# First projections of a two-layer decoder trunk moved into the stages ahead of them, and the set-up reordered

### What is the reference?

```python
def rms_norm(x, w):
    xf = x.astype(jnp.float32)
    y = xf * lax.rsqrt(jnp.mean(xf * xf, axis=-1, keepdims=True) + EPS)
    return (y * w.astype(jnp.float32)).astype(x.dtype)

def reference(x, p, positions, ...):
    for l in range(DEPTH):                       # DEPTH = 2
        h = rms_norm(x, norm_pre[l])             # x: (8, 2048, 1024)
        u = h @ w_in[l]                          # 1024 -> 7328
        (a_q, a_k, a_v, a_z, b_q, b_kv, b_kr, b_z,
         c_q, c_k, c_v, c_z, g) = jnp.split(u, split_points, axis=-1)
        oa = diff_attention(a_q, a_k, a_v, lam, rel_bias)     # 4 heads, causal, bias table
        ob = mla_attention(...)                               # 8 heads, causal, rotary part
        oc = sliding_window_attention(c_q, c_k, c_v, sw_sinks[l], rel_bias)  # 8 heads, window 128
        gates = jax.nn.sigmoid(g).reshape(B, S, N_BRANCHES, D_MODEL)
        y = (gates[:, :, 0] * ((oa * jax.nn.silu(a_z)) @ w_br_a[l])
             + gates[:, :, 1] * ((ob * jax.nn.silu(b_z)) @ w_br_b[l])
             + gates[:, :, 2] * ((oc * jax.nn.silu(c_z)) @ w_br_c[l]))
        x = x + rms_norm(y @ w_out[l], norm_post[l])
        x = x + jax.nn.sigmoid(x @ w_ple_gate[l]) * (p[l] @ w_ple_proj[l])
    return x
```

### Which lines change?

In the set-up the weights of the first two units are loaded ahead of all else, the other early weights once the first 12 tiles are transposed. The normed tiles get eight buffers in place of four, x is waited for by pairs of tiles in place of fours, and all 16 tiles are normed ahead of the bias tables. The rounding of each table to bf16 moves from VectorE to ScalarE, and the tables get four buffers. The first head is projected in four blocks of 512 rows (a query and a key unit each, in PSUM banks 0 to 3): in the set-up three blocks ahead of the third bias matmul and one behind the last; in layer 0's output stage one block behind the small projection of the last tile, one after the last tile's gate matmuls, and two at the end. The barrier of the set-up no longer waits for the store of the window biases; the first unit that overwrites their place does. `project` and `finish` are moved out of the attention functions, otherwise as they were.

```diff
--- before.py
+++ after.py
...
-FIRST = [("aq", 0, i) for i in range(4)] + [("ak", 0, i) for i in range(4)]
+FIRST = [(nm, 0, i) for i in range(4) for nm in ("aq", "ak")]
...
-    Thk = f32(12, 256); gpre0 = f32(D_)
+    f32(12, 256); gpre0 = f32(D_)
...
-    hn0 += [b16(D_), b16(D_)]
+    hn0 += [b16(D_) for _ in range(6)]
+    tb0 += [f32(256), f32(256)]
+    Thk = f32(12, 256)
...
+    def unit_bank(u):
+
+        return UPOS[u] % 4 if UPOS[u] < 8 else 6 + UPOS[u] % 2
+
+    def unit_ahead(u):
+
+        pos = UPOS[u]
+        return ALLU[pos - 4] if 4 <= pos < 8 else ALLU[pos - 2] if pos >= 10 else None
+
...
         pe.wait_ge(s_scr.h, s_scr.at("thk"))
         for hd in range(12):
+            if hd == 2:
+                pe.wait_ge(s_setv.h, s_setv.at("tv"))
+                for tb in range(3):
+                    first_units(pe, 0, tb)
             if hd >= 2:
                 pe.wait_ge(s_bc.h, s_bc.at(hd - 2, "read"))
             pe.matmul(PS(6 + hd % 2)[:, 0:256], Jsb, Thk[:, hd, :], start=True, stop=True).then_inc(s_bm.h, s_bm.mark(hd))
+        first_units(pe, 0, 3)
         stage_end(pe, "pe")
         for l in range(NL):
             pe_attention(pe, l)
                     v_tile(t + 3)
...
                 if t + 1 < NT:
                     p_tile(t + 1)
+                if l + 1 < NL and t >= NT - 2:
+                    if t == NT - 2:
+                        pe.wait_ge(s_t1.h, s_t1.at(l, NT - 1))
+                    first_units(pe, l + 1, t - (NT - 2))
+            if l + 1 < NL:
+                first_units(pe, l + 1, 2)
+                first_units(pe, l + 1, 3)
             stage_end(pe, "pe")
...
+    def project(pe, l, u):
+
+        pos = UPOS[u]
+        b = unit_bank(u)
+        kind = u[0]
+        if unit_ahead(u) is not None:
+            pe.wait_ge(s_ev.h, s_ev.at(l, unit_ahead(u)))
+        ring = ring_key(u)
+        if ring is not None and u[-1] == 0:
+            slot = RING.index(ring) % NRING
+            pe.wait_ge(s_wr[slot].h, s_wr[slot].at(l, ring))
+        if kind in ("aq", "ak", "ck", "cq"):
...
+    def first_units(pe, l, tb):
+
+        for t in range(4 * tb, 4 * tb + 4):
+            if l == 0:
+                pe.wait_ge(s_h0[t % 8].h, s_h0[t % 8].at(t))
+            else:
+                pe.wait_ge(s_hT[t % 2].h, s_hT[t % 2].at(l, t))
+        for nm in ("aq", "ak"):
+            project(pe, l, (nm, 0, tb))
...
-        for u in FIRST:
-            project(u)
...
+    def first_finished(act, l, tb):
+        for nm in ("aq", "ak"):
+            finish(act, l, (nm, 0, tb))
...
-        for u in FIRST:
-            finish(u)
...
         for t in range(NT):
-            if t == 2:
+            if t == 6:
                 act.wait_ge(s_scr.h, s_scr.at("t"))
                 act.dma_start(out=Thk, in_=AP(scr_d, 0, [[1, 128], [383, 12], [1, 256]])).then_inc(s_scr.h, s_scr.mark("thk", by=16))
-            act.wait_ge(s_xl[t // 4].h, s_xl[t // 4].at("first", t // 4))
+            act.wait_ge(s_x0[t // 2].h, s_x0[t // 2].at(t // 2))
             if t > 0:
                 act.wait_ge(s_sq.h, s_sq.n)
             act.activation(out=junk0, in_=xall[t], func=AF.Square, accum_out=stat[:, t:t + 1]).then_inc(s_sq.h, s_sq.mark("x", t))
+        def first_part(hd):
+            act.wait_ge(s_bc.h, s_bc.at(hd, "read"))
+            if hd < 4:
+                ins = act.activation(out=bA[:, 0, hd, :], in_=tb0[hd % 4], func=AF.Identity, bias=cbias[:, hd:hd + 1])
+            else:
+                ins = act.activation(out=bC0[:, 0, hd - 4, :], in_=tb0[hd % 4], func=AF.Copy)
+            ins.then_inc(s_bh.h, s_bh.mark(hd))
+
+        first_finished(act, 0, 0)
+        first_finished(act, 0, 1)
+        for hd in range(2):
+            first_part(hd)
+        first_finished(act, 0, 2)
+        for hd in range(2, 12):
+            first_part(hd)
+        first_finished(act, 0, 3)
         stage_end(act, "act")
...
                 if l + 1 < NL:
+                    if t == NT - 1:
+                        first_finished(act, l + 1, 0)
                     act.wait_ge(s_pf.h, s_pf.at(l, t))
                     if t > 0:
                         act.wait_ge(s_xq.h, s_xq.at(l, t - 1))
                     if t >= 2:
                         act.wait_ge(s_vr.h, s_vr.at(l, t - 1))
                     act.activation(out=yj[2], in_=xt[t % 6], func=AF.Square, accum_out=stat[:, 2 + t % 2:3 + t % 2]).then_inc(s_xq.h, s_xq.mark(l, t))
+            if l + 1 < NL:
+                for tb in range(1, 4):
+                    first_finished(act, l + 1, tb)
             stage_end(act, "act")
 
...
-        def tables(hd):
-
-            c = tb0[hd % 2]
+        def read_table(hd):
+
             dve.wait_ge(s_bm.h, s_bm.at(hd))
-            if hd >= 2:
-                lo_done(dve, hd - 2)
-            dve.scalar_tensor_tensor(out=c, in0=PS(6 + hd % 2)[:, 0:256], scalar=-1.0, in1=maskAC[:, 0 if hd < 4 else 1, :],
+            if hd >= 4:
+                lo_done(dve, hd - 4)
+            dve.scalar_tensor_tensor(out=tb0[hd % 4], in0=PS(6 + hd % 2)[:, 0:256], scalar=-1.0, in1=maskAC[:, 0 if hd < 4 else 1, :],
                                      op0=ALU.mult, op1=ALU.add).then_inc(s_bc.h, s_bc.mark(hd, "read"))
-            dve.wait_ge(s_bc.h, s_bc.n)
-            if hd < 4:
-                dve.tensor_scalar(out=c, in0=c, scalar1=cbias[:, hd:hd + 1], scalar2=None, op0=ALU.add).then_inc(s_bc.h, s_bc.mark(hd, "far"))
-                dve.wait_ge(s_bc.h, s_bc.n)
-                hi, lo = bA[:, 0, hd, :], bA[:, 1, hd, :]
-            else:
-                hi, lo = bC0[:, 0, hd - 4, :], bC0[:, 1, hd - 4, :]
-            dve.tensor_copy(out=hi, in_=c).then_inc(s_bc.h, s_bc.mark(hd, "hi"))
-            dve.wait_ge(s_bc.h, s_bc.n)
-            if hd < 4:
-                dve.tensor_tensor(out=lo, in0=c, in1=hi, op=ALU.subtract).then_inc(s_bc.h, s_bc.mark(hd, "lo"))
-
+
+        def second_part(hd):
+            dve.wait_ge(s_bc.h, s_bc.at(hd, "read"))
+            dve.wait_ge(s_bh.h, s_bh.at(hd))
+            dve.scalar_tensor_tensor(out=bA[:, 1, hd, :], in0=tb0[hd % 4], scalar=cbias[:, hd:hd + 1], in1=bA[:, 0, hd, :],
+                                     op0=ALU.add, op1=ALU.subtract).then_inc(s_bc.h, s_bc.mark(hd, "lo"))
 
         for g in range(4):
-            if g == 2:
-                for hd in range(4):
-                    tables(hd)
             if g == 0:
                 dve.wait_ge(s_row.h, s_row.at("gpre0"))
             dve.wait_ge(s_r0.h, s_r0.at(g))
             for t in range(4 * g, 4 * g + 4):
-                if t >= 4:
-                    dve.wait_ge(s_h0[t % 4].h, s_h0[t % 4].at(t - 4))
-                dve.scalar_tensor_tensor(out=hn0[t % 4], in0=xall[t], scalar=stat[:, 16 + t:17 + t], in1=gpre0,
+                if t >= 8:
+                    dve.wait_ge(s_h0[t % 8].h, s_h0[t % 8].at(t - 8))
+                dve.scalar_tensor_tensor(out=hn0[t % 8], in0=xall[t], scalar=stat[:, 16 + t:17 + t], in1=gpre0,
                                          op0=ALU.mult, op1=ALU.mult).then_inc(s_hn.h, s_hn.mark(0, t))
-        for hd in range(4, 12):
-            tables(hd)
+        for hd in range(12):
+            read_table(hd)
+            if 1 <= hd <= 4:
+                second_part(hd - 1)
         dve.tensor_copy(out=maskB, in_=maskAC[:, 0, 128:256])
         stage_end(dve, "dve")
...
     def pool_program(pool):
+        ring_load(pool, 0, 0)
+        ring_load(pool, 0, 1)
         for g in range(4):
             pool.wait_ge(s_sq.h, s_sq.at("x", 4 * g + 3))
             pool.wait_ge(s_r0.h, s_r0.n)
                                ).then_inc(s_ps.h, s_ps.mark())
             pool.wait_ge(s_ps.h, s_ps.n)
             pool_rsqrt(pool, stat[:, 16 + 4 * g:20 + 4 * g], 4, s_r0, g)
-            if g == 1:
-                ring_load(pool, 0, 0)
-                ring_load(pool, 0, 1)
+        pool.wait_ge(s_h0[3].h, s_h0[3].at(11))
         second_loads(pool, 0)
         for hd in range(4, 12):
-            pool.wait_ge(s_bc.h, s_bc.at(hd, "hi"))
-            pool.tensor_tensor(out=bC0[:, 1, hd - 4, :], in0=tb0[hd % 2], in1=bC0[:, 0, hd - 4, :], op=ALU.subtract
+            pool.wait_ge(s_bh.h, s_bh.at(hd))
+            pool.tensor_tensor(out=bC0[:, 1, hd - 4, :], in0=tb0[hd % 4], in1=bC0[:, 0, hd - 4, :], op=ALU.subtract
                                ).then_inc(s_bl.h, s_bl.mark(hd))
         stage_end(pool, "pool")
...
         for t in range(NT):
             sp.dma_start(out=xall[t], in_=x_d.ap()[t * 128:(t + 1) * 128, :]
-                         ).then_inc(s_xl[t // 4].h, s_xl[t // 4].mark("first", t // 4, by=16))
+                         ).then_inc(s_x0[t // 2].h, s_x0[t // 2].mark(t // 2, by=16))
         rows(sp, 0)
         for t in range(NT):
             sp.wait_ge(s_hn.h, s_hn.at(0, t))
-            sp.dma_start_transpose(out=hT[:, :, t * 128:(t + 1) * 128], in_=hn0[t % 4]).then_inc(s_h0[t % 4].h, s_h0[t % 4].mark(t, by=16))
```

(155 more changed lines are left out.)

1 line of the change is left out of this document (removed).

### Where does the old version spend its time?

The page is one execution under the profiler, slowest core; times in us unless marked ns, Lnnn a source line. Parts: engine busy times, 40 slices in busy tenths (PEclk is TensorE's granted clock), DMA queues, the critical chain, the costliest instruction groups (busy, mean ns, idle before and its releaser), DMA issues.

```text
span 2583.0 us, 50788 instructions; the slowest of 8 cores (2560.2 to 2583.0 us)
## 1 busy us (share of the span) xinstructions
PE 2129.6 (82%) x15114; PEld 1131.2 (44%) x15114; DVE 1341.4 (52%) x3010; ACT 1346.6 (52%) x2942; POOL 1079.6 (42%) x1930
## 2 busy tenths in 40 slices
PE   1678998776779889998977789887776897999898
PEld 0244555453454334443333555554544532444343
DVE  3346666677644632223562566666676455222265
ACT  3266776677756612223334677676777664222243
POOL 3133645644451035543561546365524401455343
PEclk9999998798889989998779999997969998999999
DMA  9748987789979866644954687878998787367144
GB/s 219 116 84 122 148 139 142 127 149 164 153 118 134 144 78 61 71 51 107 181 151 80 96 144 126 142 143 141 158 166 157 116 145 122 38 78 82 56 140 143
DMA packets 970948, 318.52 MB, mean 123 GB/s; under 512 B 925580, under 2 KB 954680, under 8 KB 970296
## 3 DMA queue, kind: packets, MB, share of 16 engines
q1 hardware_dynamic: 828432, 264.52, 54.2%
q0 software_dynamic: 140672, 49.16, 18.4%
q10 hardware_dynamic: 1576, 1.59, 0.3%
HBM read 137.81 MB, written 25.18 MB: 63 GB/s over the span
## 4 chain that ended last, share of the span: by engine, by line
PE 56%; DVE 9%; issue 9%; SPq 9%; DMA 6%; POOL 6%; ACT 4%; DVEq 0%; POOLq 0%; ACTq 0%
PE ps L596 13%; PE ps L603 6%; PE ps L670 5%; DMA arena<-arena 5%; SPq L1645 5%; DVE arena L1099 5%; PE ps L642 4%; PE ps L615 4%; PE ps L787 3%; PE ps L683 3%; PE ps L818 2%; PE ps L742 2%; PE ps L676 2%; PE ps L690 2%; ACT arena L945 1%
## 5 line engine op out<-in xcount | busy, mean ns | idle before, releaser
L1099 DVE TENSOR_SCALAR_CACHE_REDUCE arena<-ps 128x1024 f32<-128x1024 f32 (+7 forms) x512 | 494.6, 987 | 349.6 <-PE ps L794 87.7
L787 PE MATMUL ps<-arena 96*128 96x512 bf16 (+1 forms) x960 | 295.2, 382 | 100.9 <-DVE arena L1099 93.1
L596 PE MATMUL ps<-arena 128*128 128x512 bf16 x1536 | 366.0, 381 | 14.7 <-SPq L568 14.7
L951 ACT ACTIVATE arena<-arena 128x1152 bf16<-128x1152 f32 (+15 forms) x256 | 306.5, 1198 | 124.0 <-DMA arena<-arena 80.3
L945 ACT ACTIVATE arena<-arena 128x1152 bf16<-128x1152 f32 (+15 forms) x256 | 305.6, 1197 | 81.6 <-DVE arena L1099 77.2
L1278 DVE SCALAR_TENSOR_TENSOR arena<-arena,ps 128x512 f32<-128x512 f32 x192 | 132.0, 687 | 383.7 <-ACT arena L1002 380.6
L1002 ACT ACTIVATE arena<-ps 128x512 f32<-128x512 f32 x192 | 114.6, 597 | 414.3 <-PE ps L603 414.3
L1099 DVE TENSOR_SCALAR_CACHE_REDUCE arena<-ps,arena 128x128 f32<-128x128 f32 (+7 forms) x256 | 206.1, 816 | 167.7 <-PE ps L794 63.2
L1427 POOL TENSOR_TENSOR arena<-arena 128x512 f32<-128x512 f32 x96 | 121.9, 1270 | 303.0 <-ACT arena L890 302.6
L683 PE MATMUL ps<-arena 128*128 128x256 bf16 x1536 | 197.3, 286 | 51.1 <-DMA arena<-w_in 26.2
L596 PEld LDWEIGHTS ps<-arena 128*128 128x128 bf16 x1536 | 150.8, 98 | 197.6 <-issue 18.3
(11 more groups left out here) (190 smaller groups left out, 3621.2 us busy)
## 6 DMA issues: line engine op xcount, KB each, us to landing
arena<-w_in POOLq DMA_DIRECT2D x68, 256.0 KB, 7.1
arena<-x SPq DMA_DIRECT2D x32, 512.0 KB, 11.7
arena<-arena SPq DMA_TRANSPOSE x716, 3.8
x_scr<-arena SPq DMA_DIRECT2D x16, 512.0 KB, 3.4
arena<-x_scr SPq DMA_DIRECT2D x16, 512.0 KB, 4.1
out<-arena SPq DMA_DIRECT2D x16, 512.0 KB, 3.2
u_scr<-arena SPq DMA_DIRECT2D x14, 512.0 KB, 3.4
arena<-u_scr SPq DMA_DIRECT2D x14, 512.0 KB, 6.8
```

Of the source, the lines that this page charges most:

```text
L596: pe.matmul(PS(pg), WG[wb][:, kc, br, :], hT[:, kc, tb * 512:(tb + 1) * 512], start=kc == 0, stop=kc == 7)
L787: mm = pe.matmul(ps[:, 0:b - a], q, kr[hd % 2][p0:p0 + K, a:b], start=True, stop=True)
L951: act.activation(out=PB[slot4(n)][:, 0:N], in_=SB[s_slots(n)[0]][:, 0:N], func=AF.Exp, scale=-1.0, bias=mn[:, 4 * (n % 4) + last:4 * (n % ...
L1099: dve.tensor_scalar(out=buf[:, c0:c0 + w], in0=PSP((pair + 2 * p) % 4)[:, 0:w], scalar1=0.0, scalar2=start, op0=ALU.add, op1=ALU.min, accu ...
```

### How long did it take before?

| | before |
|---|---|
| timed executions, us | 2576.78, 2650.34 (median), 2793.96 |
| profiled execution, us | 2584.59 |
| its span, slowest core, us | 2583.0 (all cores: 2560.2 to 2583.0) |
| granted TensorE clock, slowest core | 0.919 |
| TensorE busy | 2129.6 us (82%) |
| VectorE, ScalarE, GpSimd busy | 52%, 52%, 42% |
| granted clock at 30 to 60, 60 to 96, 96 to 112 us | 1.00, 0.95, 0.90 |
| granted clock at 1316 to 1366, 1366 to 1382 us | 0.73, 0.91 |

### What was predicted before the run?

Set-up and the end of layer 0's output stage were taken as bound by serial chains across engines, TensorE mostly idle. Gains of 24 and 6 us, 30 off some 2580, gave 2550 us, range 2520 to 2605.

### Faster or slower?

Change in run time: -1.2%.

The changed kernel is faster by 1.2%: the ratio of its time to that of the kernel before is 0.9878, with a 95% interval of 0.9842 to 0.9913, or some 31 us of 2580. Executions in which one half of the chip's cores ran slower at a lower granted clock, whatever the kernel, are left out of every ratio here; without them the changed kernel took 2551.3 and 2546.26 us and the kernel before 2576.78, 2578.91 and 2579.63 (the medians over all five executions of each are 2673.06 and 2579.63; the 2650.34 in the table ahead of the change is the median of the first three). The profiled execution took 2551.3 us, with a span of 2549.5 us.

A forecast was written before the change was run, and what follows sets the result against it.

The forecast's parts named there:

- 24 in the set-up: Set-up of layer 0: its end, with the first head projected, comes at 87 us instead of 111.4, 24 us gained.
- 6 in the output stage: Layer 0's output stage: 12 us could be gained, less 4 to 6 us of push-back of the last tile; net 6 us.
- The 2550: Whole kernel: the predicted time of 2550 us, 30 us off some 2580.
- The range's upper end of 2605: Whole kernel: predicted range 2520 to 2605 us, given since timed executions scatter upward, to 2793.96.
- The end of the set-up: Layer 0's set-up: over at 87 us with the first head projected, instead of 111.4.
- normed by about 60 and transposed by about 75: Set-up: with eight buffers and no bias work between the norms, all rows normed by about 60 us, transposed by about 75.
- the ten bias tables at 11 us: Set-up: ten heads' bias tables still follow the third block, about 11 us at 1.09 us a head, then the fourth block.
- a collision of the weights loaded first with x and the transposes: Set-up, slower case: first-loaded weights hold back x and transposes, later loads delay value tiles, clock falls further: about 2600 us.
- the earlier norms and the store off the path: Set-up: norms done by about 60 us, and the window-bias store, 3.90 us on the chain, leaves the path.
- the charge of 4 to 6 us for the first block: Layer 0's output stage: the first block stands ahead of the last tile's gate matmuls, pushing that tile's chain back 4 to 6 us.
- the 12 us of three blocks: End of layer 0's output stage: four blocks of 4 us go, the last still follows the last transpose, so 12 us could be gained.
- the 4 that were put for it: Fourth block of projections: a quarter of 15.6, or 4 us; in the output stage it still follows the last transpose.

### Why was the prediction right, and where its steps were off?

**The main cause.** The kernel gained because 15.6 us of projections at the start of each layer, which had run alone behind a barrier, now run while TensorE would wait anyway. With the set-up's new order kept and the projection alone put back behind its barrier, the first score matmul of layer 0, with which its attention starts, moved from 91.8 to 109.8 us, 18.0 of the 21.9 us won there, and the ratio to before went from 0.9878 (0.9842 to 0.9913) to 0.9936 (0.9913 to 0.996). With the output stage's part alone put back, the stretch from that stage's first matmul to layer 1's first score matmul grew on cores 4 to 7 from between 183.2 and 185.4 us to between 193.9 and 194.9. The new order of loads, norms, tables and store by itself is worth 3.9 us as it stands; how that splits among the buffers, the tables and the store no run isolates.

**The 18.0 us hold only with the late loads.** With GpSimd's weight loads for the attention stage issued early in both kernels, from 53 to 60 us on by core, moving the projection into the set-up brought 9.9 us (from 106.9 to 97.0). The difference of 8.1 us is what the late loads cost the kernel whose projection waits behind the barrier (2.9) and what they win for the one that has it in the set-up (5.2). So the 21.9 us are not a sum of fixed parts.

**The sum.** A gain of 30 us off 2580 was forecast, 24 in the set-up and 6 in the output stage; it came to some 31 us (ratio 0.9878), 22 and 8 to 9. The 2550 lies between the 2546.26 and 2551.3 us that the changed kernel took. That it is nearer than its terms is luck, for two errors of 2 to 3 us go opposite ways. The range's upper end of 2605 was put there for upward scatter, which it does not cover: three of the five executions took 2673 to 2768 us, as single ones of the kernel before took 2650 and 2794.

**The end of the set-up was put 4 us too early (87 for 90.7, the end of the fourth block in the median of cores).** All rows were to be normed by about 60 and transposed by about 75, with the fourth block behind the ten bias tables at 11 us. On the profiled core the norms ended at 64.5, and the last transpose, issued at 69.95, landed at 85.0; the fourth block waited for it and not for the tables, which took 7.0 us of TensorE (71.4 to 78.4) and ended on VectorE at 79. So the tables were put 4 us too dear, and the transposes 10 us too early. With the weight loads that GpSimd issues from 68.2 on moved behind the last transpose, that one landed in 3.1 us and the wait was gone, so the loads caused it. The Trainium skill, DMA: Bandwidth & Descriptors, section SWDGE vs HWDGE vs iDMA, states that each DMA engine takes turns between the queues of software-made and hardware-made transfers. The trace agrees in so far as both kinds advanced together: the two slow transposes landed at 80.6 and 85.0, between GpSimd's loads at 80.3, 84.8 and 89.3; whether it is the turns or the order of completion that holds a transpose, no run here shows. The prediction named a collision of the weights loaded first with x and the transposes, as the way to a slower kernel; that the loads behind them would meet the last transposes it left out.

**The credit was given to the wrong part.** The prediction counted the earlier norms and the store off the path as gains. But with the projection behind the barrier these moved the first score matmul by 3.9 us alone: the drain with which GpSimd reports at the barrier ended at 94.1 us on the profiled core, with the landing of loads issued at 72 to 74, where the barrier of before fell at about 95.5. With these loads issued early the order is worth 6.8 us and not more, since they then slow the transposes. In the changed kernel the projection fills the time until the drain: the loads landed by 89.3 (70.1 + 19.2), and the last copy of the fourth block ended at 91.8. That is also why, by the first score matmul, the place that the change chose is the best of three: the loads earlier, or later behind the last transpose, gave 97.0 and 97.1 in place of 91.8. The times of the three kernels (ratios 0.9893, 0.9891 and 0.9878) are too close to tell them apart.

**In the output stage the charge of 4 to 6 us for the first block was hardly a cost.** The first block does delay the last tile's gate matmuls, by 3.5 us. But with it moved behind them the first score matmul of layer 1 came only 0.4 us earlier in the stage (0.8 core by core), since what GpSimd computes, the row scales (the factors that norm the rows) of the two last tiles, then ends last. The kernel before shows it already: there the chain of waits runs through these scales and not through the gate matmuls, which had room. Against the 12 us of three blocks 8.7 were won (7.8 core by core): the fourth block, behind 8.65 us of idle, took 5.2 us at a granted clock of 0.70, in place of the 4 that were put for it. How the remaining 2 to 3 us split was not isolated.

### What carries over to other kernels?

Work that stands alone behind a barrier and needs only a part of the stage's output is worth moving into the stage, in blocks, each behind the inputs that it needs; what it brings is the idle time that it fills, so ask first what will hold the barrier then. Look for a queue whose drain counts: a load issued late and not needed until much later can still hold the barrier until it lands. And before charging a delay to the critical path, look in the chain of waits of before whether the delayed work is on it, and whether another engine's chain ends within a few microseconds of it.

### What did the runs show of the hardware?

**GpSimd's drain waited for its own loads.** With the projection behind the barrier and the last load issued at 74.0 and landed at 93.87, it ended at 94.13; with the last one issued at 77.80 and landed at 97.19, at 97.46; in the changed kernel at 89.54, behind a landing at 89.28. Its own work was done by 80, 85 and 80. The distance of 0.26 us stands on all eight cores of the changed kernel. With the loads landed beforehand the same drain took 0.70 us.

**Three weight loads held a transpose up by 12 us.** With loads of 1024, 512 and 256 KB issued from 68.23 on, the last transpose, issued at 69.95, took 15.0 us to land, beside 3.3 for most of those ahead of the loads; on the other seven cores it took 13.6 to 16.1 us. With the loads issued behind the last transpose it took 3.1 us on every core. Both transposes that were issued amid the loads landed 0.2 to 0.3 us behind the load issued just ahead of them.

**Small GpSimd operations are slow beside VectorE instructions with two SBUF inputs.** The timeline of the changed kernel in the output stage:

```profile
1300.78 1.22 DVE L1343 TENSOR_TENSOR arena<-arena 128x1024 f32<-128x1024 f32 x1 [0.17 <-DVE arena L1339]
1301.05 2.14 POOL L1115 TENSOR_SCALAR arena<-arena 128x1 f32<-128x1 f32 x1 [0.18 <-POOL arena L1111]
1301.93 1.22 DVE L1357 SCALAR_TENSOR_TENSOR arena<-arena 128x1024 f32<-128x1024 f32 x1
1303.34 1.05 POOL L1118 TENSOR_TENSOR arena<-arena 128x1 f32<-128x1 f32 x1
...
1304.90 0.27 POOL L1115 TENSOR_SCALAR arena<-arena 128x1 f32<-128x1 f32 x1 [0.18 <-POOL arena L1111]
...
1305.82 1.22 DVE L1351 SCALAR_TENSOR_TENSOR arena<-arena,ps 128x1024 f32<-128x1024 f32 x1 [1.48 <-ACT arena L1081]
1306.01 0.26 POOL L1115 TENSOR_SCALAR arena<-arena 128x1 f32<-128x1 f32 x1 [0.17 <-POOL arena L1111]
```

The same operation on one element a partition took 2.14 us while VectorE ran instructions with two SBUF inputs (lines 1343 and 1357), 0.27 us with VectorE idle, and 0.26 us beside one that reads one input from PSUM (line 1351). The Trainium skill, GPSIMD Engine Reference, section Specifications, has GpSimd share its SBUF interfaces with VectorE, with contention for just such instructions; the trace agrees. This chain of scales is what ends last in the kernel before, and again once the first block is out of the way.

**The clock fell behind a short idle.** Three stretches of the changed kernel's set-up (stretch, its length, busy time and count of each engine, granted TensorE clock, busy share of the DMA engines, GB/s):

```profile
60.00:70.00 10.00, 8.75 (x36) 3.54 (x34) 5.63 (x7) 3.27 (x7) 1.77 (x2) 1.00 1.05 185
...
80.00:85.00 5.00, 0.00 (x0) 0.00 (x0) 0.00 (x0) 0.00 (x0) 0.34 (x1) 0.79 1.45 192
85.00:92.00 7.00, 5.83 (x16) 2.04 (x16) 0.04 (x1) 1.19 (x2) 0.00 (x0) 0.66 0.60 147
```

TensorE was idle from 78.4 to 85.2. The granted clock was at the upper level of 2.4 GHz in the first stretch (1.00), and a mix of it and the lower of 1.2 GHz in the other two; the fourth block's 16 matmuls took 5.83 us, where the third block's had taken 3.61. So a block left behind a wait costs more than a quarter of the four run in a row (15.58 / 4 = 3.9 us in the kernel before).
